# Down matrices of the experts issued from ScalarE's DMA queue, gate and up from SyncE's

## The chip, the cores and the metric

The kernel runs on one core of a Trainium2 chip. The metric is the time of one execution on the device in microseconds (us); several executions are timed and their median is taken.

## What is computed

One layer of a hybrid encoder for 384 tokens of width 1024 (256 of a prompt, and 8 sequences of 16): a token mixer (gated DeltaNet, short convolution, attention into a memory), and then a mixture of experts. The change touches only the experts:

```python
logits = xf @ w_router + b_router
top_val, top_idx = lax.top_k(logits, TOP_K)          # 4 of 32 experts for each token
gate = jax.nn.softmax(top_val, axis=-1)
...
gl = jnp.minimum(xblk @ w_gate[e] + b_gate[e], SWIGLU_LIMIT)
ul = jnp.clip(xblk @ w_up[e] + b_up[e], -SWIGLU_LIMIT, SWIGLU_LIMIT)
((ul + 1.0) * (gl * jax.nn.sigmoid(SWIGLU_ALPHA * gl))) @ w_down[e] + b_down[e]
```

Each of the 32 experts has three float32 matrices of 1024 x 1024, so 32 x 3 x 4 MB have to come from HBM.

## The kernel before

The program is written engine by engine, with semaphores between the engines. The mixer runs first; the experts follow. They are taken one at a time, n = 0 to 31, each with room for 64 token slots. Their matrices stream through a ring of eight slots of 2 MB in SBUF. A matrix is two **pieces** of 2 MB (128 partitions x 4096 float32). Every piece has a number q, which says both its slot (q modulo 8) and its place in the order in which TensorE uses the pieces. The numbers come from `order` (L232):

```python
return {"gate": 6 * n - (2 if n else 0), "up": 6 * n + 2, "down": 6 * n + (6 if n < E - 1 else 4)}[kind]
```

So TensorE's order is up(n), gate(n+1), down(n), up(n+1), and so on; for the last expert up(31) is pieces 188 and 189, down(31) is 190 and 191. In this text "gate(31) b" is the second piece of the gate matrix of expert 31.

**TensorE** counts the semaphore `used` up by one when it has finished a piece (`product`), and waits for `piece_in[q % 8]` before it begins one. For an expert n (`item`) it does: transpose the gate result; the two pieces of up(n); for even n the scatter of the pair before (L829, 24 matmuls), for odd n the gather of the next pair (L772, 48 matmuls); transpose the up result; the two pieces of gate(n+1); for even n the transposes of the slot tables; the two pieces of down(n).

**SyncE** issues all the pieces, in the function `matrix` through `half` (L367). Each issue of piece q first waits until `used` has reached q - 7, that is until piece q - 8, which had the same slot, has been used:

```python
for n in range(1, E - 1):
    matrix("gate", n + 1)
    matrix("down", n)
    matrix("up", n + 1)
matrix("down", E - 1)
```

SyncE's order is therefore the order of the numbers q. The first ten pieces are issued apart from this loop: 0 to 7 before the experts begin, 8 and 9 at its start.

**ScalarE** (L1072 to L1111) copies results out of PSUM: `g_out` the gate result (L1080), `u_out` the up result (L1084), `y_out` the down result (L1088), `x_out` the gathered tokens (L1075), `slots_out` the slot tables (L1093), and it applies the sigmoid (L1097). `g_out(n + 1, ...)` waits until `used` has reached the number of gate(n+1)'s second piece plus one, which is 6n + 6. It issues no DMA.

**VectorE** adds biases, clamps and multiplies (L1457 to L1473), and adds the scattered results to `h` (L1481).

Loads of the mixer go through SyncE too, before this loop.

Of the kernel before, what the change touches and what calls it, by code (L numbers as in the profile page):

```python
# [56 lines left out]
def build(nc, A):  # L57
# [3 lines left out]
    E = A["w_router"].shape[2]  # L61
# [15 lines left out]
    with ctx:  # L77
# [3 lines left out]
        def sem(name):  # L81
            return ctx.enter_context(nc.semaphore("s_" + name))
# [69 lines left out]
        def bank(b, n=1):  # L152
            return ps[:, b * 512:(b + n) * 512]
# [73 lines left out]
        def slot(q):  # L227

            s = SLOTS[q % 8]
            return ring[:, s, :] if s < 6 else ring2[:, s - 6, :]  # L230

        def order(kind, n):  # L232

            return {"gate": 6 * n - (2 if n else 0), "up": 6 * n + 2, "down": 6 * n + (6 if n < E - 1 else 4)}[kind]
# [29 lines left out]
        S = {n: sem(n) for n in names}  # L264
        loaded = [sem(f"loaded{k}") for k in range(6)]
        piece_in = [sem(f"piece_in{k}") for k in range(8)]
# [17 lines left out]
        wd = A["w_down"][0].rearrange("e (p t) n -> e p t n", t=KT8)  # L284
# [8 lines left out]
        def _(sp_):  # L293
# [70 lines left out]
            def half(kind, expert, k, q):  # L364

                src = weights[kind][bass.ds(expert, 1), :, 4 * k:4 * k + 4, :]
                dma(slot(q), src.rearrange("e p t n -> p (e t) n")).then_inc(piece_in[q % 8], 16)  # L367
# [21 lines left out]
            def matrix(kind, n):  # L389

                for k in range(2):
                    q = order(kind, n) + k
                    sp_.wait_ge(S["used"], q - 7)
                    half(kind, n, k, q)
# [3 lines left out]
            dma(fw[:, :], A["final_norm_w"].partition_broadcast(P)).then_inc(S["fw_in"], 16)  # L398
            for n in range(1, E - 1):
                matrix("gate", n + 1)  # L400
                matrix("down", n)
                matrix("up", n + 1)
            matrix("down", E - 1)
            sp_.wait_ge(S["overx"], 1)
            n_over = sp_.value_load(over[0:1, 0:1], min_val=0, max_val=MAX_OVER)
            with sp_.If(n_over > 0):
# [506 lines left out]
        def _(act):  # L913
# [102 lines left out]
            for t in range(TILES):  # L1016
# [7 lines left out]
                for n in range(1, len(tile_levels[t])):  # L1024
                    k = LEVEL_STEPS[t] + n
# [26 lines left out]
            for k in range(24):  # L1052
# [4 lines left out]
                src = bank(2 * (k % 4))[:, 0:TOK] if k >= EARLY else early[:, k, :]  # L1057
# [13 lines left out]
            def x_out(m, items=2):  # L1071

                for k in range(2):
                    act.wait_ge(S["xg"], 2 * m + k + 1)
                    f(xg[:, 4 * k:4 * k + 4, 0:items, :],  # L1075
                      bank(6 + k).rearrange("p (t i c) -> p t i c", t=4, i=2)[:, :, 0:items, :], ACT.Copy).then_inc(S["xe"], 1)

            def g_out(n, q0):
                act.wait_ge(S["used"], q0 + 2)
                f(g_sb[:, :], bank(0), ACT.Copy).then_inc(S["gev"], 1)  # L1080

            def u_out(n, q0):
                act.wait_ge(S["used"], q0 + 2)
                f(u_sb[:, :], bank(1), ACT.Copy).then_inc(S["ugv"], 1)  # L1084

            def y_out(n, q0, i):
                act.wait_ge(S["used"], q0 + 2)
                f(y_sb[:, i, :], bank(2), ACT.Copy).then_inc(S["yev"], 1)  # L1088

            def slots_out(count, i):  # L1090

                act.wait_ge(S["pgtr"], count)
                f(pgT[:, i, :], bank(6 + i)[:, 0:TOK], ACT.Copy).then_inc(S["pgtev"], 1)  # L1093

            def sigmoid(n):
                act.wait_ge(S["hg"], n + 1)
                f(sg[:, :], hg[:, :], ACT.Sigmoid, scale=ALPHA).then_inc(S["sgm"], 1)  # L1097

            x_out(0)
            g_out(0, 0)  # L1100
            for n in range(E):
                sigmoid(n)
                u_out(n, order("up", n))
                if n < E - 1:
                    if n % 2:
                        x_out(n // 2 + 1)
                    g_out(n + 1, order("gate", n + 1))
                if n % 2 == 0:
                    slots_out(n + 1, 0)
                    slots_out(n + 2, 1)  # L1110
                y_out(n, order("down", n), n % 2)  # L1111
            act.wait_ge(S["overx"], 1)
            n_over = act.value_load(over[0:1, 0:1], min_val=0, max_val=MAX_OVER)
            with act.If(n_over > 0):
                with act.Fori(0, MAX_OVER) as i:
                    with act.If(n_over > i):
                        n = i + E
# [473 lines left out]
```

## Time and profile before

| | |
|---|---|
| median of 3 runs | 1654.09 us (1652.89 to 1657.41) |
| profiled execution, its own time | 1652.34 us |
| span of the profiled execution | 1650.4 us |
| TensorE (PE) busy | 1500.1 us, 91% |
| VectorE (DVE), ScalarE (ACT) busy | 427.3 us, 231.7 us |
| mean granted TensorE clock | 0.932 |
| read from HBM | 449.98 MB |
| experts' stage | about 690 us to 1638 us of the span |

The span runs from the first to the last instruction of the profiled execution; its own time is 1.9 us longer. Times in the rows are us from the start of the span. The profile shows one execution; matmuls overlap in pairs, so the time of a group is that of its union, not count times mean. SPq is SyncE's instruction queue; its rows are DMA issues.

### The profile page before, as it was taken

The numbers are of one execution on the slowest core, as the hardware profiler recorded it, in microseconds if no ns is written. First come the engines' busy times: TensorE is split into PE (matmuls) and PEld (weight loads), VectorE is DVE, ScalarE is ACT, GpSimd is POOL, SyncE is SP. The second block draws the span as 40 slices with busy tenths as digits, with TensorE's granted clock in tenths as the row PEclk, the third lists the DMA queues.
The fourth block names the chain that finished last, engine by engine and source line by source line (L and its number), as shares of the span: only waits on it lengthen the run. The fifth ranks groups of instructions, "written<-read, shape, count | busy, mean of one in ns | idle before, by whom it ended". The sixth has DMA issues, their size and how long they took to land.

```text
span 1650.4 us, 15624 instructions
## 1 busy us (share of the span) xinstructions
PE 1500.1 (91%) x6907; PEld 780.7 (47%) x6907; DVE 427.3 (26%) x763; ACT 231.7 (14%) x432; POOL 0.2 (0%) x4
## 2 busy tenths in 40 slices
PE   5999677977879998799999999999999999999995
PEld 3565456666755553634443444344344344334431
DVE  2330543253333111522121212212122221221212
ACT  2210520112011001011110111111111111111101
POOL 0000000000000000000000000000000000000000
PEclk9999856988769999599999999999999999999998
DMA  8633210101004163179999999999999999999993
GB/s 296 217 102 102 62 51 1 52 1 58 0 1 132 72 266 138 74 297 428 428 428 426 429 426 430 426 428 426 428 426 429 428 426 427 427 427 428 427 428 144
DMA packets 67030, 455.67 MB, mean 276 GB/s; under 512 B 13972, under 2 KB 23353, under 8 KB 42256
## 3 DMA queue, kind: packets, MB, share of 16 engines
q1 hardware_dynamic: 66960, 454.64, 67.3%
q8 instruction: 56, 0.92, 0.2%
q14 instruction: 14, 0.11, 0.0%
HBM read 449.98 MB, written 4.64 MB: 275 GB/s over the span
## 4 chain that ended last, share of the span: by engine, by line
PE 50%; DMA 21%; DVE 2%; ACT 1%; issue 0%; DVEq 0%; ACTq 0%
PE ps L795 26%; DMA sb_ring<-in_w_up_dram 19%; PE ps L829 5%; PE ps L712 4%; PE ps L719 3%; PE ps L731 3%; PE ps L772 2%; PE ps L434 2%; DMA sb_ring<-in_w_down_dram 2%; PE ps L671 1%; PE ps L658 1%; PE ps L576 1%; PE ps L739 1%; PE ps L682 1%; DMA sb_ring<-in_w_br_dram 0%; PE ps L836 0%
## 5 line engine op out<-in xcount | busy, mean ns | idle before, releaser
L795 PE MATMUL ps<-sb_ring,sb_xg 128*64 128x512 f32 x2048 | 459.6, 598 | 24.1 <-DMA sb_ring<-in_w_up_dram 20.3
L795 PEld LDWEIGHTS ps<-sb_ring,sb_xg 128*64 128x64 f32 x2048 | 140.1, 137 | 296.5 <-issue 246.1
L795 PE MATMUL ps<-sb_ring,sb_hidT 128*64 128x512 f32 x1024 | 228.0, 598 | 2.7 <-DVE sb_hidT L1473 2.0
L795 PEld LDWEIGHTS ps<-sb_ring,sb_hidT 128*64 128x64 f32 x1024 | 72.4, 138 | 143.6 <-issue 137.6
L1457 DVE TENSOR_TENSOR sb_hg<-ps,sb_biases 128x512 f32<-128x512 f32 x32 | 22.1, 692 | 416.7 <-PE ps L434 416.7
L484 PE MATMUL ps<-sb_xn,sb_ring 128*128 128x384 f32 x384 | 127.2, 495 | 0.0
L1481 DVE TENSOR_TENSOR sb_h<-sb_h,ps 128x512 f32<-128x512 f32 x102 | 65.6, 684 | 146.3 <-PE ps L829 138.1
L484 PEld LDWEIGHTS ps<-sb_xn,sb_ring 128*128 128x128 f32 x384 | 74.5, 194 | 52.3 <-issue 3.2
L772 PEld LDWEIGHTS ps<-sb_onehot,sb_xn 128*128 128x128 f32 x768 | 88.9, 196 | 14.7 <-issue 12.2
L772 PE MATMUL ps<-sb_onehot,sb_xn 128*128 128x128 f32 x768 | 92.0, 281 | 2.0 <-DVE sb_pg L1444 2.0
L829 PE MATMUL ps<-sb_y_sb,sb_pgT 64*128 64x512 f32 x384 | 86.9, 599 | 0.7 <-ACT sb_y_sb L1088 0.7
L712 PE MATMUL ps<-sb_xn,sb_ring 128*128 128x384 f32 x224 | 74.5, 486 | 0.0
L1468 DVE TENSOR_TENSOR sb_hidT<-ps,sb_biases 128x512 f32<-128x512 f32 x32 | 22.0, 688 | 161.8 <-PE ps L434 161.8
L1080 ACT ACTIVATE sb_g_sb<-ps 128x512 f32<-128x512 f32 x32 | 19.1, 597 | 317.5 <-PE ps L795 317.5
L576 PE MATMUL ps<-sb_xn,sb_ring 128*128 128x384 f32 x160 | 60.3, 515 | 0.0
L829 PEld LDWEIGHTS ps<-sb_y_sb,sb_pgT 64*128 64x128 f32 x384 | 34.6, 186 | 52.8 <-issue 42.7
L712 PEld LDWEIGHTS ps<-sb_xn,sb_ring 128*128 128x128 f32 x224 | 42.6, 190 | 29.6
L1088 ACT ACTIVATE sb_y_sb<-ps 128x512 f32<-128x512 f32 x32 | 19.1, 597 | 209.9 <-PE ps L795 209.9
L1084 ACT ACTIVATE sb_u_sb<-ps 128x512 f32<-128x512 f32 x32 | 19.1, 597 | 191.4 <-PE ps L795 191.4
L731 PE MATMUL ps<-sb_ring,sb_rq 128*128 128x512 f32 x96 | 41.5, 594 | 1.3 <-DVE sb_rq L1378 1.3
L576 PEld LDWEIGHTS ps<-sb_xn,sb_ring 128*128 128x128 f32 x160 | 30.2, 204 | 14.8 <-issue 1.8
L434 PEld LDWEIGHTS ps<-sb_cst,sb_g_sb 128*128 128x128 f32 x128 | 17.8, 208 | 26.8 <-issue 26.8
(294 smaller groups left out, 1206.6 us busy)
## 6 DMA issues: line engine op xcount, KB each, us to landing
sb_ring<-in_w_gate_dram SPq DMA_DIRECT2D x64, 2048.0 KB, 34.7
sb_ring<-in_w_up_dram SPq DMA_DIRECT2D x64, 2048.0 KB, 32.7
sb_ring<-in_w_down_dram SPq DMA_DIRECT2D x64, 2048.0 KB, 30.5
sb_ring<-in_w_in_dram SPq DMA_DIRECT2D x12, 2048.0 KB, 10.2
sb_ring<-in_w_br_dram SPq DMA_DIRECT2D x2, 2048.0 KB, 7.9
sb_ring<-in_w_o_dram SPq DMA_DIRECT2D x2, 2048.0 KB, 8.4
sb_ring<-in_w_mem_kv_dram SPq DMA_DIRECT2D x1, 2048.0 KB, 14.7
sb_ring<-in_cache_mem_k_dram SPq DMA_DIRECT2D x1, 2048.0 KB, 15.0
```

The source lines that it names most:

```text
L434: return nc.tensor.transpose(out, in_, ident[0:n, 0:n])
L484: last = mm(bank(q % 8)[:, 0:TOK], piece(n % 4)[:, t, c * P:(c + 1) * P], xnT[:, t, :], start=(t == 0), stop=(t == KT8 - 1))
L576: ins = mm(bank(3 - 2 * (k % 2))[:, 0:TOK], piece(n % 4)[:, t, c * P:(c + 1) * P], xnT[:, t, :], start=(t == 0), stop=(t == KT8 - 1))
L712: last = mm(bank(2 * (k % 4))[:, 0:TOK], w[:, t, c * P:(c + 1) * P], xnT[:, t, :], start=(t == 0), stop=(t == KT8 - 1))
L719: last = mm(bank(2 * (k % 4) + 1)[:, 0:TOK], w[:, k0 + j, c * P:(c + 1) * P], src[:, j, :], start=(j == 0), stop=(j == kn - 1))
L731: last = mm(bank(3 * half + a), mg[:, j, a * P:(a + 1) * P], piece(n % 4)[:, j, :], start=(j == 0), stop=(j == KT8 - 1))
L772: last = mm(bank(6 + t // 4)[:, (t % 4) * P:(t % 4) * P + items * CAP], x2[:, a, t, :], onehot[:, a, 0:items, :], start=(a == 0), stop=(a ...
L795: last = mm(o, x(k), columns(kind, w, i, j), start=(k == 0), stop=(k == KT8 - 1))
L829: last = mm(bank(banks[j]), pgT[64 * j:64 * j + 64, i, a * P:(a + 1) * P], y_sb[64 * j:64 * j + 64, i, :], start=(i == 0), stop=(i == item ...
L1457: v.tensor_tensor(kc4(hg[:, :]), kc4(bank(3)), bias, ALU.add).then_inc(S["gbd"], 1)
L1468: v.tensor_tensor(hidT[:, :, :, :], kc4(bank(4)), bias, ALU.add).then_inc(S["ubd"], 1)
L1481: v.tensor_tensor(o, o, bank(banks[j]), ALU.add).then_inc(S["accrd"], 1)
```

## The change

The two pieces of down(n), for n from 1 to 31, are no longer issued by SyncE. ScalarE issues them in its own DMA queue, right after the copy `g_out` of gate(n). The condition on `used` is the same, q - 7. SyncE keeps gate and up, and the two pieces of down(0). TensorE and VectorE are unchanged, and so are slots, numbers and sizes.

```diff
             for n in range(1, E - 1):
                 matrix("gate", n + 1)
-                matrix("down", n)
                 matrix("up", n + 1)
-            matrix("down", E - 1)
             sp_.wait_ge(S["overx"], 1)
...
+            def down_pieces(n):
+
+                for k in range(2):
+                    q = order("down", n) + k
+                    act.wait_ge(S["used"], q - 7)
+                    src = wd[n:n + 1, :, 4 * k:4 * k + 4, :]
+                    act.dma_start(slot(q), src.rearrange("e p t n -> p (e t) n")).then_inc(piece_in[q % 8], 16)
+
...
                     g_out(n + 1, order("gate", n + 1))
+                    down_pieces(n + 1)
                 if n % 2 == 0:
                     slots_out(n + 1, 0)
```

SyncE at the end of the expert loop, with the last two pairs of down pieces (`sb_ring` and `sb_ring_75` are the two areas of the ring; a row is an issue, `x2` two alike):

```order
-L367 DMA sb_ring_75<-in_w_down_dram 128x4096 [waits s_used]
-L367 DMA sb_ring<-in_w_down_dram 128x4096 [waits s_used]
 L367 DMA sb_ring<-in_w_up_dram 128x4096 [waits s_used] x2
-L367 DMA sb_ring<-in_w_down_dram 128x4096 [waits s_used]
-L367 DMA sb_ring_75<-in_w_down_dram 128x4096 [waits s_used]
```

Down(30) stood ahead of up(31) and down(31) behind it; SyncE's last pieces are now those of up(31).

ScalarE in the first experts, before the change (expert 0 from its sigmoid, then expert 1):

```order
L1097 ACTIVATE sb_sg<-sb_hg 128x512 [waits s_hg]
L1084 ACTIVATE sb_u_sb<-ps 128x512 [waits s_used]
L1080 ACTIVATE sb_g_sb<-ps 128x512 [waits s_used]
L1093 ACTIVATE sb_pgT<-ps 128x384 [waits s_pgtr] x2
L1088 ACTIVATE sb_y_sb<-ps 128x512 [waits s_used]
L1097 ACTIVATE sb_sg<-sb_hg 128x512 [waits s_hg]
L1084 ACTIVATE sb_u_sb<-ps 128x512 [waits s_used]
L1075 ACTIVATE sb_xg<-ps 128x512 [waits s_xg] x2
L1080 ACTIVATE sb_g_sb<-ps 128x512 [waits s_used]
L1088 ACTIVATE sb_y_sb<-ps 128x512 [waits s_used]
```

The same place with the change (line numbers of ScalarE's functions are lower by two there):

```order
L1095 ACTIVATE sb_sg<-sb_hg 128x512 [waits s_hg]
L1082 ACTIVATE sb_u_sb<-ps 128x512 [waits s_used]
L1078 ACTIVATE sb_g_sb<-ps 128x512 [waits s_used]
L1103 DMA sb_ring<-in_w_down_dram 128x4096 [waits s_used] x2
L1091 ACTIVATE sb_pgT<-ps 128x384 [waits s_pgtr] x2
L1086 ACTIVATE sb_y_sb<-ps 128x512 [waits s_used]
L1095 ACTIVATE sb_sg<-sb_hg 128x512 [waits s_hg]
L1082 ACTIVATE sb_u_sb<-ps 128x512 [waits s_used]
L1073 ACTIVATE sb_xg<-ps 128x512 [waits s_xg] x2
L1078 ACTIVATE sb_g_sb<-ps 128x512 [waits s_used]
L1103 DMA sb_ring_75<-in_w_down_dram 128x4096 [waits s_used]
L1103 DMA sb_ring<-in_w_down_dram 128x4096 [waits s_used]
```

Each expert has two DMA issues more on ScalarE, between the copy of the gate result and the copies of the slot tables or of the down result.

## Rows read from the trace of the kernel before

**Rows 1.** The page: span, and clock and DMA share in tenths, GB/s, in 40 slices.
```profile
span 1650.4 us, 15624 instructions
...
PEclk9999856988769999599999999999999999999998
DMA  8633210101004163179999999999999999999993
GB/s 296 217 102 102 62 51 1 52 1 58 0 1 132 72 266 138 74 297 428 428 428 426 429 426 430 426 428 426 428 426 429 428 426 427 427 427 428 427 428 144
```

**Rows 2.** Busy time of two long stretches (PE, PEld, DVE, ACT, POOL; PEclk, DMA, GB/s).
```profile
900.00:1080.00 180.00, 179.38 (x911) 75.09 (x911) 39.56 (x68) 22.73 (x41) 0.00 (x0) 1.00 1.01 427
1080.00:1260.00 180.00, 172.08 (x868) 71.10 (x866) 38.13 (x65) 20.41 (x36) 0.00 (x0) 1.00 1.01 427
```

**Rows 3.** What PE waited for from 722 to 1640 us (total, times, longest).
```profile
PE ps L795 <- DMA sb_ring<-in_w_up_dram: 20.3, 22, 1.5
```

**Rows 4.** PE's timeline at the first wait for a piece (start, us, what).
```profile
1021.04 7.09 PE L795 MATMUL ps<-sb_ring,sb_xg 128*64 128x512 f32 x32
...
1081.57 3.65 PE L795 MATMUL ps<-sb_ring,sb_xg 128*64 128x512 f32 x16 [0.41 <-DMA sb_ring<-in_w_up_dram]
```

**Rows 5.** The page: DMA queues (packets, MB, share of 16 engines), and the pieces' landing.
```profile
q1 hardware_dynamic: 66960, 454.64, 67.3%
q8 instruction: 56, 0.92, 0.2%
...
sb_ring<-in_w_gate_dram SPq DMA_DIRECT2D x64, 2048.0 KB, 34.7
sb_ring<-in_w_up_dram SPq DMA_DIRECT2D x64, 2048.0 KB, 32.7
sb_ring<-in_w_down_dram SPq DMA_DIRECT2D x64, 2048.0 KB, 30.5
```

**Rows 6.** PE's timeline at the end of the experts.
```profile
1595.06 7.09 PE L795 MATMUL ps<-sb_ring,sb_xg 128*64 128x512 f32 x32
...
1602.89 7.09 PE L795 MATMUL ps<-sb_ring,sb_hidT 128*64 128x512 f32 x32
1609.90 0.75 PE L434 MATMUL ps<-sb_cst,sb_g_sb 128*128 128x128 f32 x4
1610.58 3.65 PE L795 MATMUL ps<-sb_ring,sb_xg 128*64 128x512 f32 x16
1614.83 3.65 PE L795 MATMUL ps<-sb_ring,sb_xg 128*64 128x512 f32 x16 [0.59 <-DMA sb_ring<-in_w_up_dram]
...
1621.90 8.79 PE L795 MATMUL ps<-sb_ring,sb_hidT 128*64 128x512 f32 x32 [1.97 <-DVE sb_hidT L1473]
```

**Rows 7.** SPq's issues of gate(31) and down(31): ns, starts; us to landing.
```profile
L367 SPq DMA_DIRECT2D sb_ring<-in_w_gate_dram x2: 328/328/328, 1554.0 to 1558.2; - x2
...
DMA to landing us min/median/max: 36.3/36.7/37.0
...
L367 SPq DMA_DIRECT2D sb_ring<-in_w_down_dram x2: 327/328/328, 1584.2 to 1589.1; - x2
...
DMA to landing us min/median/max: 35.4/35.4/35.4
```

**Rows 8.** ACT's timeline in one expert.
```profile
1127.68 0.60 ACT L1080 ACTIVATE sb_g_sb<-ps 128x512 f32<-128x512 f32 x1 [12.46 <-PE ps L795]
1128.18 0.87 ACT L1093 ACTIVATE sb_pgT<-ps 128x384 f32<-128x384 f32 x2
1135.51 0.60 ACT L1088 ACTIVATE sb_y_sb<-ps 128x512 f32<-128x512 f32 x1 [6.46 <-PE ps L795]
```

**Rows 9.** SPq's gate and down issues from 720 to 760 us; landing times of all there.
```profile
L367 SPq DMA_DIRECT2D sb_ring<-in_w_gate_dram x4: 328/378/432, 722.1 to 745.9; - x4
L367 SPq DMA_DIRECT2D sb_ring<-in_w_down_dram x4: 327/327/328, 726.9 to 759.2; - x4
...
DMA to landing us min/median/max: 10.5/17.1/20.9
```

## Prediction

> **What bounds the kernel now.** I looked first for the stage that the change touches. In the 40 slices of the page [rows 1] the moved bytes stand at 426 to 430 GB/s from the nineteenth slice on, until the last, with the granted clock at 9 (90% or more): that is the experts' stage. One rate for 900 us, whatever TensorE does beside it, is the mark of a stream at its limit. The long stretches [rows 2] say the same: DMA share 1.01, 427 GB/s. A piece of 2 MB (2.097 million bytes) then takes 2.097 / 0.4275 = 4.90 us; the last landings agree: down(31)'s pieces are issued at 1584.2 and 1589.1 and each lands 35.4 us later [rows 7], so 4.9 apart.
>
> TensorE is nearly as full. From 900 to 1080 us it is busy 179.4 of 180 us, from 1080 to 1260 only 172.1, at the same DMA rate [rows 2]. The timeline shows where the difference begins: the first wait for a piece, of 0.41 us, is at 1081 [rows 4]. Up to there TensorE lives on pieces that landed ahead; two experts take 1077.5 - 1021.0 = 56.5 us of its time (from up(n)'s start to up(n+2)'s; the second start is one 3.65 us half ahead of the wait, 1081.57 - 0.41 - 3.65 = 1077.5) [rows 4], while their twelve pieces take 12 x 4.90 = 58.8. The reserve shrinks by 2.3 us in each pair, then is gone. After that TensorE waits in all 20.3 us, never over 1.5 us, always for a gate or up piece (their matmuls share a line, and the name of the tile says up for both) [rows 3].
>
> So the end is set by the last byte plus what TensorE has left to do behind it. The last piece lands at 1589.1 + 35.4 = 1624.5 [rows 7], and down(31)'s matmuls end at 1621.90 + 8.79 = 1630.7 [rows 6]. Both parts can move: the date of the last byte, and the tail behind it.
>
> **The change, part by part.**
>
> *Bytes and rate.* Nothing is added or removed; 31 x 2 pieces change queue. Every piece now travels in one queue, q1, on all 16 engines, at a share of 1.01. The trace has no two large queues side by side, so the rate of two is the one unknown. I take the same rate. Bounds: the steady slices lie between 426 and 430 GB/s [rows 1], and I allow one per cent either way, 9 us over the 900 us of the stream.
>
> The Trainium skill, "DMA: Bandwidth & Descriptors", in the section on issuing engines, says that DMAs started by different engines run on the same 16 DMA engines and interleave, and that a second issuing engine saves only the time to initiate. The same page puts the ceiling of the fabric at 435 GB/s. An estimate from that page alone: a stream that rose from 427.5 to 435 would save 1.7% of 900 us, 15 us. No run here shows 435 held.
>
> *Issue cost.* An issue takes SyncE 0.33 us [rows 7]. On ScalarE that makes 2 x 0.33 = 0.66 us in each expert, behind the copy `g_out`. What stands behind: the slot tables in even experts, which start at once after `g_out` and would be 0.7 us late, and the copy of the down result 6.5 us later [rows 8]. The slot tables are wanted by TensorE only after down(n) and up(n+1), two products of 7 us [rows 6]. ScalarE is busy 20.4 of 180 us [rows 2]. Cost 0; if that cover were gone it would be 0.66 us x 31 = 20 us, and more than ten times the cover is there. SyncE's own waits on `used` for gate and up don't change, since what it passed in between was due earlier.
>
> *Date of issue.* Before, the pieces of down(n) went out when `used` reached 6n - 1 and 6n. Now ScalarE waits for 6n in `g_out` and copies for 0.60 us [rows 8], so the first goes out some 4.2 us later (a piece of 3.5 us, half a product [rows 6], and the copy), the second 0.7 to 1.1 us later. That matters only if the queues run dry. Ahead of the steady state the cover is thinnest: a gate piece issued at 745.9 lands 20.9 us later, at 766.7 [rows 9]; down(2) would now be issued at about 760 (its second half went out at 759.2, on the end of gate(2) [rows 9]). Some 7 us of landings, more than a piece, remain. Later a piece waits 30 to 35 us for its turn [rows 5], and 1 to 4 us of delay hides in that. For down(31) the delay is longer (`used` 186 in place of 183 and 184), but up(31) is in the other queue then. Cost 0 in bytes moved.
>
> *Order of arrival.* This is the term that counts. One queue delivers in order. With two queues that each have work on the same engines, I expect the engines to alternate, so that each queue gets half. The nearest row: the 56 instruction packets of q8 took 0.2% of 16 engines' span, 0.002 x 16 x 1650 / 56 = 0.94 us each [rows 5]; a packet that had queued behind q1's backlog would have needed 30 us. (The same page of the skill, section on queues and rings, has each engine go round-robin between queues a packet at a time; by that rule, the trace agrees.) Down(n) is issued when some five pieces of up(n) and gate(n+1) wait ahead of it or are on their way. At half rate its two pieces take 4 x 4.9 = 19.6 us and overtake them. The bytes that have landed by any moment are the same as before, but two of the pieces among them are down pieces that TensorE wants only after gate(n+1). So gate(n+1)'s second piece lands up to two pieces, 9.8 us, later.
>
> In mid-stream this costs nothing at the end: TensorE waits earlier and for another piece, the stream never stops. The reserve is used up sooner: gate's lateness against its need is about 6 us (below), at 2.3 us a pair that is 2 to 3 pairs, so the first wait comes near 1081 - 2.5 x 56.5 = 940, say 940 to 1020.
>
> At the end nothing follows that could absorb it. Gate(31)'s second piece landed at 1558.2 + 37.0 = 1595.2 [rows 7], with six pieces behind it. Now down(30) goes ahead, and only the four of up(31) and down(31) come after: it lands at 1624.5 - 4 x 4.9 = 1604.9. From there TensorE's work is a chain [rows 6]: half of gate(31), 3.5; slot tables 1602.9 - 1602.1 = 0.8; down(30) 7.0; transposes of the gate result 0.7; first half of up(31) 3.5. Sum 15.5, so the second half of up(31) starts at 1620.4 to 1620.6, not at 1614.83: **+5.8 us** (1620.6). All that follows hangs on this row: the 1.97 us wait for VectorE, down(31), 8.79. Down(31)'s pieces have landed by 1624.5 and are wanted from 1627.7 on; the stream's last landing falls off the path.
>
> *Clock.* Down(31) took 8.79 us where others took 7.09, behind waits of 0.59 and 1.97 us [rows 6]. Without the 0.59 it may stay at full clock (-1.8), and the wait before gate(31) could bring the lower level once more (+1.8). The waits up to 1.5 us in mid-stream left the clock at 1.00 [rows 2, 3]. I take 0, and 4.0 to 7.6 as the ends of the tail's term.
>
> Sum against the profiled execution: 1652.3 + 5.8 = 1658.1. The median of the runs shown is 1.75 us above it, so against the median 1654.1 + 5.8 = **1659.9**.
>
> **Rivals.**
>
> *The queues are served by age, or the alternation favours SyncE.* Then down(n) lands in its old place, since it is still issued ahead of up(n+1), and nothing moves: 1654. For it: the rows have no second large queue. Against it: the q8 packets. The median landing of down would stay at 27 us or more.
>
> *The second queue raises the rate (faster).* With one ring there is a seam between one piece and the next; a second ring with work could fill it. A share of 1.01 [rows 2] speaks against much to gain; for it, that the steady 427.5 is half a per cent below the highest slice, 430 [rows 1]. At 1% more, the last byte comes 9 us earlier, and the tail of +5.8 stays: 1651. It turns faster from 5.8 / 900 = 0.65% on. (The skill's ceiling, as estimated above, would with the tail give 1645.)
>
> *Two streams cost rate.* Alternating between two matrices makes every engine jump between addresses. At 1% less: 1654.1 + 9 + 5.8 = 1669.
>
> *The change doesn't do what it says*: if ScalarE's issues were much later than `g_out`, say held up by an issue of several us, TensorE would wait for down, and the time would be over 1669. The 0.33 us of SyncE speak against it.
>
> **How the numbers follow.** A measurement of this kernel can tell about 0.3%, 5 us, from no change. Forecast (alternating queues, same rate, tail of 4.0 to 7.6): 0.52. Served by age: 0.17. Faster rate: 0.15. Slower rate: 0.12. Late issues: 0.04. The forecast's 0.52 lies around the bound of 5 us: some 0.34 above it, 0.18 within. Slower 0.34 + 0.12 + 0.04 = 0.50; same 0.18 + 0.17 = 0.35; faster 0.15. The range 1649 to 1668 leaves out most of the slow rate's and half of the fast rate's case, which is under 2 in 10. The forecast's own range is 1658 to 1662.
>
> **What the new profile would show.** GB/s of 426 to 430 in the same slices: the rate is as taken. Median landing of down near 20 us (half rate for two pieces), up below 30, gate above 35: the queues alternate. First wait of TensorE for a piece between 940 and 1020, and mid-stream waits still at or under 1.8 us each, before the second halves of gate. Gate(31)'s second piece about four pieces ahead of the last landing, and no wait for up(31)'s second half. ScalarE's issues of some 0.3 us. A last landing away from 1624.5 by over 4 us would prove the rate term wrong; a down landing of 27 us or more, the order term.

## The result, and the profile after

| | before | with the change |
|---|---|---|
| median | 1654.19 us (1652.89 to 1657.41, 14 runs) | 1659.59 us (1656.54 to 1664.19, 14 runs) |
| ratio | | 1.0033, 95% interval 1.0025 to 1.0041 |
| profiled execution, span | 1650.4 us | 1658.0 us |
| last piece lands | 1624.5 | 1626.4 |
| down(31)'s matmuls start | 1621.90 | 1629.49 |

Slower by 5.5 us, with an interval of 4.1 to 6.8 us. The 7.6 us between the two spans are more than that because executions differ ahead of the experts: the first gather (L772) started at 690.15 us before and 692.12 us in the profiled execution of the change, and between 690.0 and 694.7 in those of the experiments. So the runs are compared below by stretches that begin with the experts' stream.

The page of the changed kernel answers to [rows 1, 5]. Clock, DMA share in tenths and GB/s of the 40 slices, then the queues (packets, MB, share of 16 engines), then the issues (count, KB, median us to landing):

```profile
span 1658.0 us, 15624 instructions
...
PEclk9999757887759999699999999999999999999998
DMA  8633210101003263279999999999999999999992
GB/s 294 216 102 102 62 51 1 51 1 58 0 1 126 77 262 139 78 308 428 428 426 428 427 427 428 428 427 429 427 428 427 428 428 427 427 427 428 426 408 107
...
q1 hardware_dynamic: 58032, 324.61, 48.4%
q10 hardware_dynamic: 8928, 130.03, 18.5%
...
sb_ring<-in_w_gate_dram SPq DMA_DIRECT2D x64, 2048.0 KB, 36.5
sb_ring<-in_w_up_dram SPq DMA_DIRECT2D x64, 2048.0 KB, 27.1
sb_ring<-in_w_down_dram ACTq DMA_DIRECT2D x62, 2048.0 KB, 15.4
```

ScalarE's pieces travel in q10, 130 MB of them, and the rate of the two queues together is that of the one: 426 to 429 GB/s in the full slices. The last but one, 408, is not full: from 1608 to 1614 us the DMA share was only 0.60 to 0.87, since nothing but up(31) was on its way until ScalarE issued down(31) at 1610.6. The last landing was not later for it, as the next paragraphs show; before, too, the share fell ahead of the last landing (0.78 from 1614 to 1618 us, 0.48 from 1618 to 1622). The shares add up as well, 48.4 + 18.5 = 66.9% against 67.3% for q1 alone before. What has moved is the time from issue to landing: down from 30.5 to 15.4 us, up from 32.7 to 27.1, gate from 34.7 up to 36.5.

The answer to [rows 3], what TensorE waited for from 722 us on (total, times, longest), and the first of these waits in the timeline, which answers to [rows 4]:

```profile
PE ps L793 <- DMA sb_ring<-in_w_gate_dram: 25.3, 22, 3.1
...
956.31 3.65 PE L793 MATMUL ps<-sb_ring,sb_xg 128*64 128x512 f32 x16 [2.18 <-DMA sb_ring<-in_w_gate_dram]
```

The first wait comes at 956 us, not 1081, and it stands before the second half of a gate matrix. The end of the experts, timeline of TensorE, answers to [rows 6]:

```profile
1601.73 3.65 PE L793 MATMUL ps<-sb_ring,sb_xg 128*64 128x512 f32 x16
1606.90 3.65 PE L793 MATMUL ps<-sb_ring,sb_xg 128*64 128x512 f32 x16 [1.52 <-DMA sb_ring<-in_w_gate_dram]
1610.49 0.87 PE L432 MATMUL ps<-sb_cst,sb_pg 128*128 128x128 f32 x6
1611.29 7.09 PE L793 MATMUL ps<-sb_ring,sb_hidT 128*64 128x512 f32 x32
1618.31 0.75 PE L432 MATMUL ps<-sb_cst,sb_g_sb 128*128 128x128 f32 x4
1618.98 7.09 PE L793 MATMUL ps<-sb_ring,sb_xg 128*64 128x512 f32 x32
...
1629.49 8.78 PE L793 MATMUL ps<-sb_ring,sb_hidT 128*64 128x512 f32 x32 [1.97 <-DVE sb_hidT L1480]
```

The issues behind it, gate(31)'s from SyncE and down(31)'s from ScalarE (ns, starts; then us to landing), answer to [rows 7]:

```profile
L367 SPq DMA_DIRECT2D sb_ring<-in_w_gate_dram x2: 328/328/328, 1562.4 to 1565.9; - x2
...
DMA to landing us min/median/max: 37.1/39.0/41.0
...
L1103 ACTq DMA_DIRECT2D sb_ring<-in_w_down_dram x2: 334/390/446, 1550.4 to 1550.8; - x2
...
DMA to landing us min/median/max: 15.0/19.7/24.3
...
L1103 ACTq DMA_DIRECT2D sb_ring<-in_w_down_dram x2: 334/389/444, 1610.6 to 1611.0; - x2
...
DMA to landing us min/median/max: 10.9/13.1/15.4
```

(The pair at 1550.4 is down(29).) Gate(31)'s second piece lands at 1565.9 + 41.0 = 1606.9, the last piece at 1611.0 + 15.4 = 1626.4: 19.5 us, four pieces, apart. Before it was 1624.5 - 1595.2 = 29.3 us, six pieces. From 1606.90 on TensorE has no gap until it waits for ScalarE's copy of up(31)'s result. The start of down(31)'s matmuls lay 1624.52 - 1621.90 = 2.62 us ahead of the last landing before; it lies 1629.49 - 1626.37 = 3.12 us behind it now. The tail is 5.74 us longer, and that is the whole difference.

ScalarE's timeline in one expert, against [rows 8]:

```profile
1136.20 0.60 ACT L1078 ACTIVATE sb_g_sb<-ps 128x512 f32<-128x512 f32 x1 [14.20 <-PE ps L793]
1136.21 0.82 ACTq L1103 DMA_DIRECT2D sb_ring<-in_w_down_dram  x2
1137.08 0.87 ACT L1091 ACTIVATE sb_pgT<-ps 128x384 f32<-128x384 f32 x2 [0.28 <-PE ps L432]
```

The two issues take 0.82 us together. They start 0.01 us after the copy has started, not after it has ended.

### The profile page after: what moved, and what is told of

The parts are those of the page before. It is cut to its first block, busy times and chain, and to the rows that moved or that the text cites. A ratio compares the mean times of both kernels' runs of the same rounds, so it can differ in the third digit from the quotient of the medians.

```text
span 1658.0 us, 15624 instructions
## 1 busy us (share of the span) xinstructions
PE 1506.5 (91%) x6907; PEld 785.5 (47%) x6907; DVE 427.5 (26%) x763; ACT 233.5 (14%) x432; POOL 0.2 (0%) x4
## 3 DMA queue, kind: packets, MB, share of 16 engines
q1 hardware_dynamic: 58032, 324.61, 48.4%
q10 hardware_dynamic: 8928, 130.03, 18.5%
## 4 chain that ended last, share of the span: by engine, by line
PE 42%; DMA 29%; DVE 2%; ACT 1%; issue 0%; DVEq 0%; ACTq 0%
DMA sb_ring<-in_w_gate_dram 29%; PE ps L793 23%; PE ps L710 4%; PE ps L717 3%; PE ps L729 3%; PE ps L432 2%; PE ps L770 1%; PE ps L827 1%; PE ps L669 1%; PE ps L656 1%; PE ps L574 1%; PE ps L680 1%; PE ps L737 1%; DMA sb_ring<-in_w_br_dram 0%; PE ps L834 0%; DVE sb_xn L1400 0%
## 6 DMA issues: line engine op xcount, KB each, us to landing
sb_ring<-in_w_gate_dram SPq DMA_DIRECT2D x64, 2048.0 KB, 36.5
sb_ring<-in_w_up_dram SPq DMA_DIRECT2D x64, 2048.0 KB, 27.1
sb_ring<-in_w_down_dram ACTq DMA_DIRECT2D x62, 2048.0 KB, 15.4
```

## The experiments

Two numbers, read from the profiled execution of each run, compare them all. The **stream** is the time from the issue of gate(2)'s first piece, where it begins to run without a gap, to the last landing. The **tail** is the start of down(31)'s matmuls less the last landing. Three theories stand against each other. Theory 1 is the prediction's: the stream doesn't change and the tail does, by the order in which pieces arrive. Theory 2 is a cost of each piece that ScalarE issues or that travels in a second queue. Theory 3 is the later date at which the down pieces are issued. Each ratio is against the kernel before as timed beside that run (medians 1653.32 to 1654.19 us); the last column is (ratio - 1) x 1654.

| run | pieces in ScalarE's queue | stream | tail | tail against before | ratio (95%) | in us |
|---|---|---|---|---|---|---|
| before | 0 | 902.37 | -2.62 | | | |
| the change | 62 | 902.19 | 3.12 | +5.7 | 1.0033 (1.0025 to 1.0041) | +5.5 |
| swap30 | 0 | 902.25 | 4.27 | +6.9 | 1.0040 (1.0027 to 1.0052) | +6.6 |
| only30 | 2 | 902.51 | 8.01 | +10.6 | 1.0055 (1.0038 to 1.0072) | +9.1 |
| only31 | 2 | 902.49 | 7.90 | +10.5 | 1.0065 (1.0051 to 1.0079) | +10.8 |
| undo2 | 58 | 902.19 | 1.39 | +4.0 | 1.0017 (1.0008 to 1.0026) | +2.8 |
| undo8 | 46 | 902.50 | -2.63 | 0.0 | 0.9995 (0.9986 to 1.0003) | -0.8 |
| late | 0 | 902.42 | -2.62 | 0.0 | 0.9992 (0.9983 to 1.0001) | -1.3 |
| gate_act | 58 | 902.32 | 8.07 | +10.7 | 1.0063 (1.0049 to 1.0076) | +10.4 |

The stream is 902.2 to 902.5 us in all of them, with 0, 2, 46, 58 or 62 pieces in the second queue.

**swap30: the order without the second queue.** On the kernel before:

```diff
-                matrix("gate", n + 1)
-                matrix("down", n)
+                first, second = (("down", n), ("gate", n + 1)) if n == 30 else (("gate", n + 1), ("down", n))
+                matrix(*first)
+                matrix(*second)
                 matrix("up", n + 1)
```

> All pieces stay in SyncE's one queue; only down(30) is put ahead of gate(31) there. Theory 1 (order of arrival: what costs is that two down pieces land before gate(31), which then lands two pieces, 9.8 us, later, with nothing behind it to absorb that): the end moves as with the change, +5.7 us, near 1659.9; gate(31)'s second piece lands four pieces before the last. Theory 2 (a cost of each piece that ScalarE issues or that a second queue carries, 5.4 us / 62 = 0.09 us a piece): no piece is there, 1654.2. Theory 3 (the later date at which down is issued): 1654.2, nothing of down is issued later.

Measured: 1660.47 us, ratio 1.0040. The timeline of TensorE at the place:

```profile
1600.69 9.72 PE L796 MATMUL ps<-sb_ring,sb_xg 128*64 128x512 f32 x32 [4.99 <-DMA sb_ring<-in_w_gate_dram]
...
1629.34 8.78 PE L796 MATMUL ps<-sb_ring,sb_hidT 128*64 128x512 f32 x32 [1.97 <-DVE sb_hidT L1474]
```

One pair exchanged in one queue costs as much as the whole change; ScalarE has no part in it. The tail is 1.2 us longer than the forecast 5.7, because here the wait for gate(31) is 5.0 us in one, and the matmuls behind it took 9.72 us where 7.09 is usual (the granted clock was 0.50 from 1601 to 1604 us, and 0.75 in the next 4 us). Theories 2 and 3 gave 1654.2.

**only30: one pair in the second queue.** On the change, in SyncE's loop and in ScalarE's:

```diff
+                if n != 30:
+                    matrix("down", n)
                 matrix("up", n + 1)
+            matrix("down", E - 1)
...
-                    down_pieces(n + 1)
+                    if n + 1 == 30:
+                        down_pieces(n + 1)
```

> Only down(30)'s two pieces go through ScalarE's queue. Theory 1, with the queues alternating: down(30) overtakes here not only gate(31) but also the second piece of up(30), since SyncE's queue is deeper by the two pieces of down(29) when down(30) is issued; up(30)'s second piece lands 9.8 us later and the chain of TensorE's work from there to the end gives +9 us, 1663, more than the whole change. Theory 2 (0.09 us for each piece): +0.2, 1654.4. Theory 3 (later date): under +0.5.

Measured: 1664.00 us, ratio 1.0055. This is the median of five executions; a sixth took 5101 us, for which no run shows a reason, and is left out (with it the median is 1664.52). Two pieces out of 62 cost more than all 62. The second piece of up(30), issue and landing, and the waits for it and for its first half:

```profile
L367 SPq DMA_DIRECT2D sb_ring<-in_w_up_dram x1: 327/327/327, 1549.8 to 1549.8; - x1
...
DMA to landing us min/median/max: 45.5/45.5/45.5
...
1585.51 5.08 PE L796 MATMUL ps<-sb_ring,sb_xg 128*64 128x512 f32 x16 [5.47 <-DMA sb_ring<-in_w_up_dram]
1595.30 5.30 PE L796 MATMUL ps<-sb_ring,sb_xg 128*64 128x512 f32 x16 [4.72 <-DMA sb_ring<-in_w_up_dram]
```

It lands at 1549.8 + 45.5 = 1595.3, where in the kernel before up(30)'s second half started at 1585.4: two pieces later, as theory 1 had it. The two queues share the engines evenly meanwhile. From 1576 to 1594 us of this run they moved (packets, MB, share of 16 engines; q10 is ScalarE's):

```profile
q10 hardware_dynamic: 254, 3.90, 51.1%
q1 hardware_dynamic: 259, 3.75, 49.1%
```

Both waits are followed by slower matmuls (5.08 and 5.30 us for 3.65, at a granted clock of 0.50 at first). The first slowing is over before the second wait ends; the second is the 1.6 us by which the tail of 10.6 exceeds the forecast 9.

**undo2: the last two pairs back in SyncE's queue.** On the change:

```diff
+                if n >= 30:
+                    matrix("down", n)
                 matrix("up", n + 1)
+            matrix("down", E - 1)
...
-                    down_pieces(n + 1)
+                    if n + 1 < 30:
+                        down_pieces(n + 1)
```

> The change, but down(30) and down(31) are back in SyncE's queue. Theory 1: gate(31) lands in time again, but gate(30) still lands two pieces late, and TensorE regains only 1.2 us in each expert (29.4 us of stream against 28.2 us of its work), so most of the tail's loss stays: +4.2 us, 1658.4. Theory 2: 58 of 62 pieces, +5.1, 1659.3. A bare reading of my prediction, by which only the last expert's order counts: 1654.2.

Measured: 1656.80 us, ratio 1.0017; tail +4.0. Gate(31) lands in its old place, and still most of the loss stays:

```profile
1580.09 3.65 PE L796 MATMUL ps<-sb_ring,sb_xg 128*64 128x512 f32 x16 [1.61 <-DMA sb_ring<-in_w_gate_dram]
1583.58 7.04 PE L796 MATMUL ps<-sb_ring,sb_hidT 128*64 128x512 f32 x32
...
1591.22 7.09 PE L796 MATMUL ps<-sb_ring,sb_xg 128*64 128x512 f32 x32
```

The wait is for gate(30), and behind it TensorE works to the end without a further wait for a piece: it is behind, and nothing is left to be late. "Only the last expert's order counts" has fallen. The tail's +4.0 meets the forecast of 4.2; the times give +2.8, with an interval of 1.3 to 4.3.

**undo8: the last eight pairs back.** The same edit with 24 for 30.

> The change, but down(24) to down(31) are back in SyncE's queue; 46 of 62 pieces still go through ScalarE's. Theory 1: eight experts at 1.2 us each regain the 5.8 us before the end, 1654.2, with median landing of down on ScalarE's queue and the early first wait (near 956 us) as with the change. Theory 2: 46/62 of 5.4 = +4.0, 1658.2. Theory 3 (date): the same, +4.0.

Measured: 1653.47 us, ratio 0.9995, tail unchanged to 0.01 us. The timeline in mid-stream is that of the change:

```profile
955.68 3.65 PE L796 MATMUL ps<-sb_ring,sb_xg 128*64 128x512 f32 x16 [1.94 <-DMA sb_ring<-in_w_gate_dram]
```

46 pieces through ScalarE's queue cost nothing. So neither the issue on ScalarE nor the second queue has a price for each piece: the +4.0 of theories 2 and 3 lies far outside the interval of -2.3 to +0.5 us.

**only31: the other end of the order.** On the change:

```diff
+                matrix("down", n)
                 matrix("up", n + 1)
...
-                    down_pieces(n + 1)
+                    if n + 1 == 31:
+                        down_pieces(n + 1)
```

(the first line without a condition, and no down(31) in SyncE's queue).

> Only down(31)'s two pieces go through ScalarE's queue. Theory 1: they are issued after gate(31) is used, while down(30)'s second piece and up(31) are still on their way in SyncE's queue; they take half the rate, so up(31)'s second piece becomes the last to land, near 1624.5, 9.8 us later than before, and the chain from it gives +9 to +10 us, 1664. Theory 2 (0.09 us a piece): 1654.4.

Measured: 1664.76 us, ratio 1.0065. TensorE's waits in up(31):

```profile
1618.82 6.49 PE L795 MATMUL ps<-sb_ring,sb_xg 128*64 128x512 f32 x16 [3.59 <-DMA sb_ring<-in_w_up_dram]
1628.57 5.04 PE L795 MATMUL ps<-sb_ring,sb_xg 128*64 128x512 f32 x16 [3.26 <-DMA sb_ring<-in_w_up_dram]
```

Up(31)'s second piece lands 0.6 us ahead of the last (1628.5 and 1629.1), and the chain behind it lies wholly after the stream. The forecast of 9 to 10 was short by the clock: 5.04 us for 3.65 behind the second wait. In the change itself this doesn't happen. There down(30) doesn't stand in SyncE's queue ahead of up(31), whose second piece landed at 1619.1, before TensorE came to it at about 1622.5.

**late: the date of issue.** On the kernel before, in `matrix`:

```diff
-                    sp_.wait_ge(S["used"], q - 7)
+                    sp_.wait_ge(S["used"], q - 7 + (1 if kind == "down" else 0))
```

> All pieces in SyncE's queue in the old order, but each down piece waits for one used piece more (q - 6 for q - 7) before it is issued, some 3.5 us, which holds back what stands behind it in SyncE too. Theory 3 (the later date of issue is the cost): +5 us. Theory 1: the stream has 30 us of issued pieces in hand, nothing moves, 1654.2 within 1.

Measured: 1653.57 us, ratio 0.9992. Down's median landing fell from 30.5 to 27.0 us, so the pieces were issued 3.5 us later, and nothing moved. Theory 3 falls for mid-stream and end.

**gate_act: gate in the second queue in place of down.** On the kernel before:

```diff
-                matrix("gate", n + 1)
+                if n == 1:
+                    matrix("gate", n + 1)
                 matrix("down", n)
                 matrix("up", n + 1)
...
                 u_out(n, order("up", n))
+                if 1 <= n < E - 2:
+                    gate_pieces(n + 2)
```

(`gate_pieces` is `down_pieces` with the gate matrices.)

> The other way round: gate(3) to gate(31), 58 pieces, go through ScalarE's queue, issued behind the copy of the up result at which their slots come free; down and up stay in SyncE's. Theory 1 (any matrix that overtakes pieces wanted before it costs the end what they are late): gate(31) now lands in good time, but it has overtaken the second piece of up(30), which lands 9.8 us later; TensorE's waits stand before up's second pieces, and the end moves by +9, 1662.5 to 1663.5. A reading by which gate is the critical matrix and should be given its own queue: 1653.5 or below. Theory 2 (0.09 us a piece in a second queue): +5.0, 1658.5.

Measured: 1664.35 us, ratio 1.0063. The waits moved to up's pieces, 25.1 us in all:

```profile
PE ps L796 <- DMA sb_ring<-in_w_up_dram: 25.1, 21, 2.8
```

So there is no favoured matrix here. The forecast of 9 was short by the clock again (5.35 us for 3.65 behind the wait of 2.8; granted clock 0.60 in the first 2.6 us).

**fw_early_stream: the stream's start.** The other half of the prediction's frame was that the end is the last byte's date plus the tail. On the kernel before, SyncE's wait for VectorE, which ended at 721.5 us, goes behind the pieces that it held back:

```diff
-            sp_.wait_ge(S["accrd"], 6)
-            dma(fw[:, :], A["final_norm_w"].partition_broadcast(P)).then_inc(S["fw_in"], 16)
             for n in range(1, E - 1):
                 matrix("gate", n + 1)
                 matrix("down", n)
                 matrix("up", n + 1)
+                if n == 2:
+                    sp_.wait_ge(S["accrd"], 6)
+                    dma(fw[:, :], A["final_norm_w"].partition_broadcast(P)).then_inc(S["fw_in"], 16)
```

> The kernel before, but SyncE's wait for VectorE (until 721.5 us) and the load of the final norm's weights behind it stand after the pieces of expert 3, so that gate(2)'s two pieces go out near 710 and 714 us, when the DMA engines are idle. If the end is set by the date of the last byte plus the tail, as the prediction says, the stream is 7 to 8 us earlier and so is the end: 1646.8. If the end were set by TensorE's own work or by the tail alone, nothing moves.

Measured: 1647.19 us, ratio 0.9961 (0.9947 to 0.9974): 6.5 us faster than before, 12.4 us faster than the change by the medians; it beats both. Windows of 10 us, first of the kernel before, then of this one (PE, PEld, DVE, ACT, POOL busy; clock; DMA share; GB/s):

```profile
710.00:720.00 10.00, 10.00 (x32) 3.43 (x28) 2.57 (x4) 0.60 (x1) 0.00 (x0) 0.91 0.32 138
720.00:730.00 10.00, 10.00 (x37) 3.37 (x36) 3.01 (x5) 0.00 (x0) 0.00 (x0) 0.75 0.74 265
```

```profile
710.00:720.00 10.00, 10.00 (x30) 3.31 (x26) 2.57 (x4) 0.60 (x1) 0.00 (x0) 0.89 1.00 424
720.00:730.00 10.00, 10.00 (x38) 3.31 (x37) 3.00 (x5) 0.00 (x0) 0.00 (x0) 0.77 0.55 206
...
750.00:760.00 10.00, 9.79 (x53) 4.19 (x53) 1.81 (x3) 1.19 (x2) 0.00 (x0) 1.00 1.01 418
```

In the first window (424 - 138) x 10 us = 2.9 MB more are moved, 1.4 pieces; part is given back at once and near 755. Gate(2)'s second piece had landed at 723.8, but the next piece, down(1)'s first, could only be issued at 726.7, when its slot in the ring came free. From the first gather to the last landing it took 929.7 us, not 934.4: 4.7 us, where I had expected 7 to 8. So the start falls short of the forecast, though the median of 1647.19 meets the 1646.8: that is in part luck. In the profiled execution, the fastest of the five, the rest is the clock. Down(31) took 7.09 us instead of 8.79 behind the same waits, at a granted clock of 1.00 in its first 4 us against 0.60 before. Whether the clock stayed up in the other four executions no run shows.

**fw_early_stream_two_queues: both.** The same edit on the change.

> The same earlier start with the change's two queues. By addition of the two terms: 1646.8 + 5.4 = 1652.2. By my model of the queues it is less: with the first pieces out of the way, the later date of down's issue leaves the engines idle for some 4 us in the first experts (down is the only piece that can be issued there), so 1656, 3 us under the change alone. This is the one place where theory 3 (date of issue) should show.

Measured: 1657.73 us, ratio 1.0025 (1.0016 to 1.0034): 1.3 us under the change, where a plain sum of the two effects (+5.5 - 6.5) gives 1653 and the forecast was 3 us under. The intervals of the two ratios overlap, so by the times alone the 1.3 us are not shown; that there is far less than 6.5 is. The tail is that of the change, 3.13 us. The start is not that of the experiment before; 730 to 740 us:

```profile
730.00:740.00 10.00, 10.00 (x52) 3.46 (x48) 0.00 (x0) 1.47 (x3) 0.00 (x0) 1.00 0.64 249
```

With one queue this window of the early stream moves 436 GB/s. The windows of the two runs don't match exactly, since the first gather started 3.0 us later here, but the issues do. The next piece in the ring's order is down(1)'s first. ScalarE issues it beside `g_out`, at 732.7 us, 5.6 us after gate(2)'s last piece had landed (727.1); with one queue SyncE issued it 2.9 us after that landing (726.7, 723.8). The difference, 2.7 us, is about what the stream is longer by: from the first gather to the last landing it takes 932.3 us against 929.7. That is still 2.0 less than the change's 934.3, and with the change's tail it accounts for the time. This is the one place where the date of issue costs.

## Why the prediction was right

**The time.** 1659.9 forecast, 1659.59 measured; +5.8 forecast, +5.5 measured. An agreement to 0.3 us is partly luck, since the measured difference is known only to within 4.1 to 6.8.

*What bounds it.* The last byte's date plus the tail. Shown: the stream is constant to 0.3 us over nine kernels, and the median follows the tail within its interval; an earlier start moves the end. One reading of the old trace was inexact: TensorE did not wait only for gate and up pieces. One of its waits, 0.71 us at 1575.6, was for a down piece. Nothing in the sum rests on it.

*Rate.* Taken as unchanged, with 9 us either way. The stream took 902.19 us for 902.37. Both rivals on the rate fall, to within 0.02%. The last landing at 1626.4 instead of 1624.5 is no sign against this, since the experts began 1.97 us later in that execution. (The Trainium skill, "DMA: Bandwidth & Descriptors", on issuing engines: a second issuing engine doesn't add bandwidth. The trace agrees, 427 to 428 GB/s with one queue and with two; the steady stream did not reach the 435 of the same page.)

*Issue cost.* Taken as 0.33 us each and hidden. On ScalarE two took about 0.8 us together, single ones up to 1.5 us, and undo8 shows that 46 of them cost nothing at the end.

*Date of issue.* The size was off for the better: the issue doesn't wait for the end of the copy, only for the semaphore. Counted from the first gather, down(2)'s first piece went out 2.9 us later than before, not 4.2, and its second no later at all, not 0.7. `late` shows that 3.5 us would not have mattered. At the start of the stream the cover held in the change: down(1)'s first piece was issued at 731.8, before gate(2)'s first had landed (734.5). It is gone once the stream starts early, as the last experiment shows. At the end down(31) went out so late that the engines were partly idle from 1608 to 1614 us, which I had not foreseen. The last landing did not move by it; why not, no run separates.

*Order of arrival.* Alternation at half rate each: down(29)'s pieces landed 15.0 and 24.3 us after the issue, so its pair took the time of about four pieces, 19.6 us, and 4.7 us more. Most of that lies ahead of the pair's first packet: in only30 ScalarE's queue moved nothing until 1575.1, 3.4 us after the issue. When down(29) was issued, the four pieces of up(29) and gate(30) were on their way, not five as I had said. I had named "near 20 us" for the median of down; it is 15.4, since a pair's two values lie near 14 and 24 and the median falls on the upper edge of the lower ones. Gate(31)'s second piece was four pieces from the last, not six, as forecast. The rival of queues served by age falls with it.

*Tail.* +5.8 forecast, +5.74 in the profiled executions. TensorE's rows between 1606.90 and 1629.49 are the chain as listed.

*Clock.* Taken as 0 in the tail: down(31) took 8.78 us, as before. In mid-stream I had said waits of at most 1.8 us; there were one of 1.84 and two clearly longer ones (2.18 and 3.06), and the longest brought the granted clock down, from 1.00 to a mean of 0.66 in the next 3 us (part of them at the lower level, 1.2 GHz). The wait in the timeline, and two windows of the clock behind it:

```profile
1370.49 5.35 PE L793 MATMUL ps<-sb_ring,sb_xg 128*64 128x512 f32 x16 [3.06 <-DMA sb_ring<-in_w_gate_dram]
```

```profile
1370.00:1373.00 3.00, 2.51 (x8) 0.92 (x10) 0.00 (x0) 0.00 (x0) 0.00 (x0) 0.66 0.99 421
...
1376.00:1380.00 4.00, 4.00 (x22) 1.61 (x22) 0.00 (x0) 1.36 (x3) 0.00 (x0) 1.00 1.03 438
```

Nothing of it reached the end, because TensorE has 1.2 us to spare in each expert: the wait two experts later is 0.37 us instead of the usual 1.5, and two experts further on it is 1.50 again. Why this one wait is longer than its neighbours no run shows; undo2 and undo8 have it at the same place (2.88 and 3.06 us).

**What was incomplete** is one sentence, that at the end "nothing follows that could absorb it", as if the last gate matrix alone mattered. undo2 shows the mechanism in its full form: late gate matrices hold TensorE 5.8 us further back against the stream than before, it regains 1.2 us in each expert, and so by this sum the order of the last five experts or so must be right (5.8 / 1.2); the runs themselves show that two are too few and eight are enough. The number for the change came out the same, because there every gate is late.

Not tried: whether the engines would alternate in another ratio with pieces of another size, and why the early stream kept the clock up in down(31).

## What to carry to other kernels

In this kernel the DMA engines ran without a gap for 900 us, and there a second queue added no bandwidth; it only changed who was served first. Where yours do the same, expect no more of it. Ask then which piece is overtaken and when the consumer wants it: in mid-stream a wrong order only shifts waits, but within the last few stages it lengthens the work that is left when the last byte lands. And look at the start of the stream before its middle: here one wait and one small load in front of the big ones were worth about as much (6.5 us, 4.7 of it in the stream) as the whole question of queues (5.5).

## What the runs showed of the hardware

- Two DMA queues with work on the same 16 engines shared them evenly. In only30 a pair issued at 1571.7 and 1572.1 landed at 1586.7 and 1596.5, 9.8 us apart, twice the 4.9 us of a piece alone, and from 1576 to 1594 us ScalarE's queue took 51.1% of the engines' time and SyncE's 49.1%, at 426 GB/s together. In the change the sum stayed at 427 to 428 GB/s over stretches of 180 us (900 to 1440 us).
- A DMA issue on ScalarE starts beside the ACTIVATE that precedes it in the program (0.01 us after its start, in all 31 experts of the change), if its own semaphore condition is met. Who wants it behind the copy has to wait for the copy's semaphore.
- TensorE's granted clock: over all profiled kernels the waits for pieces up to 2.0 us left the matmuls behind them at full speed (3.65 us for 16). Of six between 2.1 and 2.8 us three did (2.18, 2.69, 2.78) and three didn't (2.12, 2.66, 2.77: 5.05 to 6.67 us), so the length of the wait alone doesn't settle it. All of 2.82 us and more were followed by slower ones. The wait of 1.97 us before down(31), 0.7 us behind another one, was followed by 8.5 to 8.8 us in ten of the eleven profiled kernels and by 7.09 us in one.
